# The last product of a hybrid encoder layer: its group of three Strassen products first, its group of four last, and the lower token tiles completed first

### Which function is being tuned?

```python
def rmsnorm(x, w):
    xf = x.astype(jnp.float32)
    y = xf * lax.rsqrt(jnp.mean(xf * xf, axis=-1, keepdims=True) + EPS)
    return (y * w.astype(jnp.float32)).astype(x.dtype)

def reference(x, mem, positions, ...):      # x: (1, 512, 1024) float32
    h = rmsnorm(x, norm_mix)
    # three token mixers (latent attention, gated DeltaNet, memory attention), gated and summed
    x = x + merged @ w_out
    h = rmsnorm(x, norm_ffn)
    gu = h @ ffn_w_gate_up                  # (512, 5632), D_FF = 2816
    x = x + (jax.nn.silu(gu[..., :D_FF]) * gu[..., D_FF:]) @ ffn_w_down   # the last product
    return rmsnorm(x, final_norm)
```

### What was edited?

The three products 2, 3, 6 are made in steps 0 to 10, the four products 1, 4, 5, 7 in steps 11 to 21, with the PSUM banks as the new table gives them. In the two last steps the order is product 1, 4, 5 and then 7, each for both steps. Two of the first three products (2 and 3) are copied out of PSUM by ScalarE and added later; product 6 is added straight from PSUM. Now the quarters of row 1 (tiles 2 and 3) are completed first, then those of row 0 (tiles 0 and 1). Tiles 2 and 3 are stored whole, tiles 0 and 1 in halves. ScalarE scales tile 3 after it has taken the second root.

```diff
-FINAL = [(half, 2 * row + t) for half, row in ((0, 0), (1, 0), (0, 1), (1, 1)) for t in range(2)]
+FINAL = [(half, 2 * row + t) for half, row in ((1, 1), (0, 1), (1, 0), (0, 0)) for t in range(2)]
-FIRST_FOUR, LAST_THREE = (1, 4, 7, 5), (2, 3, 6)
+PRODUCT_BANKS = ({2: 0, 3: 2, 6: 4}, {1: 6, 4: 0, 5: 2, 7: 4})
...
-        factors = lambda s: 4 if s < NP else 3
+        factors = lambda s: 3 if s < NP else 4
         def units_of(s):
-            return [slice(2, 3), slice(0, 2)] if s == STEPS - 1 else [slice(0, factors(s))]
+            return [slice(0, 1), slice(1, 4)] if s == STEPS - 1 else [slice(0, factors(s))]
... sync: the stores
-            for t in (0, 1):
+            for t in (2, 3):
                 sp.wait_ge(y_ready[t], 1)
                 sp.dma_start(ot[t], y_out[t]).then_inc(out_stored, 16)
-            for t in (2, 3):
+            for t in (0, 1):
+                sp.wait_ge(y_left[t], 1)
+                sp.dma_start(ot[t][:, left], y_out[t][:, left]).then_inc(out_stored, 16)
                 sp.wait_ge(y_ready[t], 1)
-                sp.dma_start(ot[t][:, left], y_out[t][:, left]).then_inc(out_stored, 16)
-            for t in (2, 3):
-                sp.wait_ge(y_right[t], 1)
                 sp.dma_start(ot[t][:, right], y_out[t][:, right]).then_inc(out_stored, 16)
... tensor
-                for m, a_unit, w_unit in ((1, 1, 0), (4, 0, 1), (7, 3, 2), (5, 2, 3)) if s < NP else ((2, 1, 0), (3, 0, 2), (6, 2, 1)):
+                for m, a_unit, w_unit in ((2, 1, 0), (3, 0, 2), (6, 2, 1)) if s < NP else ((1, 1, 0), (4, 0, 1), (5, 2, 3), (7, 3, 2)):
                     ins = down_product(s, m, a_unit, w_unit)
-            for m, a_unit, w_unit in ((3, 0, 2), (2, 1, 0)):
+            for m, a_unit, w_unit in ((1, 1, 0), (4, 0, 1), (5, 2, 3)):
                 for s in (STEPS - 2, STEPS - 1):
...
-                    down_product(s, 6, 2, 1, (t,))
+                    down_product(s, 7, 3, 2, (t,))
... scalar
             for s in range(1, STEPS):
                 if s == NP + 1:
-                    stage(0, 4)
-                    stage(1, 7)
+                    stage(0, 2)
+                    stage(1, 3)
...
-                if s == NP + 1:
-                    stage(2, 5)
-                if s == NP + 8:
-                    for n in range(2):
-                        final_squares(n)
             root_tables()
-            for n in (2, 3):
+            for n in range(4):
                 final_squares(n)
-            root("final", small[:, 2, 0:2], small[:, 1, 0:2], 0)
+            root("final", small[:, 2, 2:4], small[:, 1, 2:4], 0)
             for n in (4, 5):
                 final_squares(n)
+
+            def scaled_row(t):
+                A(y_out[t], y_out[t], scale=rstd[:, 32 + t:33 + t]).then_inc(y_ready[t], 1)
+
             act.wait_ge(rstd_final, 1)
             act.wait_ge(xw_ready, 4)
-            for t in range(2):
-                A(y_out[t], y_out[t], scale=rstd[:, 32 + t:33 + t]).then_inc(y_ready[t], 1)
+            scaled_row(2)
             for n in (6, 7):
                 final_squares(n)
-            root("final", small[:, 2, 2:4], small[:, 1, 2:4], 1)
+            root("final", small[:, 2, 0:2], small[:, 1, 0:2], 1)
+            scaled_row(3)
             act.wait_ge(rstd_final, 2)
             act.wait_ge(xw_ready, 6)
-            for t in (2, 3):
-                A(y_out[t][:, 0:512], y_out[t][:, 0:512], scale=rstd[:, 32 + t:33 + t]).then_inc(y_ready[t], 1)
+            for t in (0, 1):
+                A(y_out[t][:, 512:D], y_out[t][:, 512:D], scale=rstd[:, 32 + t:33 + t]).then_inc(y_ready[t], 1)
... vector, inside the steps
-                if s < NP:
+                if NP <= s < STEPS:
                     step_landed(dve, s)
                     d = dw[s % 3]
                     tt(d[:, 0, :], d[:, 0, :], d[:, 3, :], ALU.subtract).then_inc(dw_diff, 1)
...
                 if s == NP + 1:
                     for t in range(2):
-                        take(1, t, (0, 0, 1), (1, 1, 1))
+                        take(6, t, (1, 1, 1))
...
                 if s == NP + 2:
+                    add_staged(0, 2, 1, 0)
+                if s == NP + 3:
                     for t in range(2):
-                        released(dve, ("M", 1, t))
-                    add_staged(0, 4, 0, 0)
-                if s == NP + 3:
-                    add_staged(0, 4, 1, 0)
+                        released(dve, ("M", 6, t))
+                    add_staged(0, 2, 1, 1, -1)
                 if s == NP + 4:
-                    add_staged(1, 7, 0, 0)
+                    add_staged(1, 3, 0, 1)
                 if s == NP + 5:
-                    add_staged(2, 5, 0, 0, -1, x2_ready)
-                if s == NP + 6:
-                    add_staged(2, 5, 0, 1)
+                    add_staged(1, 3, 1, 1)
... vector, after the steps
             for t in range(2):
-                take_part(3, t, 0, 1, 1, x2_ready)
+                take_part(1, t, 1, 1, 1, x2_ready)
             for t in range(2):
-                take(3, t, (1, 1, 1))
-            final_means(0)
+                take(1, t, (0, 0, 1))
             for t in range(2):
-                take_part(2, t, 1, 0, 1, x2_ready)
-            root_of("final", slice(0, 2), rstd[:, 32:34], 0, rstd_final)
+                take_part(4, t, 1, 0, 1, x2_ready)
             for t in range(2):
-                released(dve, ("M", 3, t))
-                take(2, t, (1, 1, -1))
+                released(dve, ("M", 1, t))
+                take(4, t, (0, 0, 1))
+            final_means(1, 0)
             for t in range(2):
-                released(dve, ("M", 2, t))
-                take_part(6, t, 1, 1, 1, x2_ready)
-            final_means(1)
-            root_of("final", slice(2, 4), rstd[:, 34:36], 1, rstd_final)
+                take_part(5, t, 0, 1, 1, x2_ready)
+            root_of("final", slice(2, 4), rstd[:, 34:36], 0, rstd_final)
+            for t in range(2):
+                released(dve, ("M", 4, t))
+                take(5, t, (0, 0, -1))
+            for t in range(2):
+                released(dve, ("M", 5, t))
+                take_part(7, t, 0, 0, 1, x2_ready)
+            final_means(0, 1)
+            root_of("final", slice(0, 2), rstd[:, 32:34], 1, rstd_final)
```

More of the change, by code:

```diff
@@ L281, in psum_uses @@
         use(("u", f), (2 * n + 5) % 8)
-    for group in (FIRST_FOUR, LAST_THREE):
-        for i, m in enumerate(group):
+    for group in PRODUCT_BANKS:
+        for m, b in group.items():
             for t in range(2):
-                use(("M", m, t), 2 * i + t)
+                use(("M", m, t), b + t)
     return uses
@@ L551, in hybrid_encoder_kernel @@
         y_ready = [sem(f"y_ready{t}") for t in range(NT)]
-        y_right = [sem(f"y_right{t}") for t in range(NT)]
+        y_left = [sem(f"y_left{t}") for t in range(NT)]
         xw_ready = sem("xw_ready")
@@ L621, in step_landed @@
         def step_landed(eng, s):
-            eng.wait_ge(dw_landed[s % 3], 16 * sum(3 if i < NP else 2 for i in range(s % 3, s + 1, 3)))
+            eng.wait_ge(dw_landed[s % 3], 16 * sum(2 if i < NP else 3 for i in range(s % 3, s + 1, 3)))
         def step_free(eng, s):
@@ L627, in step_free @@
             elif s - 2 == NP - 1:
-                filled(eng, ("M", FIRST_FOUR[-1], 1))
+                filled(eng, ("M", 6, 1))
             else:
                 eng.wait_ge(step_used, s - 1 - (s - 2 > NP - 1))
-        factors = lambda s: 4 if s < NP else 3
+        factors = lambda s: 3 if s < NP else 4
         def units_of(s):
-            return [slice(2, 3), slice(0, 2)] if s == STEPS - 1 else [slice(0, factors(s))]
+            return [slice(0, 1), slice(1, 4)] if s == STEPS - 1 else [slice(0, factors(s))]
         tile_of = lambda g, d: g if d == 0 else NT - 1 - g
@@ L733, in _ @@
                 sp.dma_start(slot[:, 0, :], w_top[i, :, left]).then_inc(landed, 16)
-                if s < NP:
+                if s >= NP:
                     sp.dma_start(slot[:, 3, :], w_low[i, :, right]).then_inc(landed, 16)
-                pair = (s_low if s < NP else s_top)[i, :, :].rearrange("p (u n) -> p u n", u=2)
+                pair = (s_top if s < NP else s_low)[i, :, :].rearrange("p (u n) -> p u n", u=2)
                 sp.dma_start(slot[:, 1:3, :], pair).then_inc(landed, 16)
             ot = out[0].rearrange("(t p) d -> t p d", p=P)
-            for t in (0, 1):
+            for t in (2, 3):
                 sp.wait_ge(y_ready[t], 1)
                 sp.dma_start(ot[t], y_out[t]).then_inc(out_stored, 16)
-            for t in (2, 3):
+            for t in (0, 1):
+                sp.wait_ge(y_left[t], 1)
+                sp.dma_start(ot[t][:, left], y_out[t][:, left]).then_inc(out_stored, 16)
                 sp.wait_ge(y_ready[t], 1)
-                sp.dma_start(ot[t][:, left], y_out[t][:, left]).then_inc(out_stored, 16)
-            for t in (2, 3):
-                sp.wait_ge(y_right[t], 1)
```

(45 more changed lines are left out.)

### Where does the old version spend its time?

The page is one execution under the profiler, slowest core; times in us unless marked ns, Lnnn a source line. Parts: engine busy times, 40 slices in busy tenths (PEclk is TensorE's granted clock), DMA queues, the critical chain, the costliest instruction groups (busy, mean ns, idle before and its releaser), DMA issues.

```text
span 1039.6 us, 14399 instructions
## 1 busy us (share of the span) xinstructions
PE 1019.1 (98%) x5792; PEld 848.5 (82%) x5792; DVE 578.5 (56%) x771; ACT 408.7 (39%) x592; POOL 220.2 (21%) x293
## 2 busy tenths in 40 slices
PE   8999999999999999999999999999999999999996
PEld 7889898856678999888888888888888888888884
DVE  6785447577757788565251525443333323367786
ACT  6545555655432212543232223442222222235656
POOL 4010000625763331000000001002442223302002
PEclk9999999999999999999999999999999999999999
DMA  9422230000100014135544538527678773336552
GB/s 293 154 83 79 65 128 2 1 2 11 16 17 2 2 43 123 61 101 194 165 150 144 173 121 268 140 81 177 137 166 173 166 176 85 104 111 210 162 186 108
DMA packets 110643, 118.91 MB, mean 114 GB/s; under 512 B 13350, under 2 KB 91634, under 8 KB 110321
## 3 DMA queue, kind: packets, MB, share of 16 engines
q1 hardware_dynamic: 102528, 90.45, 28.8%
q0 software_dynamic: 7888, 27.47, 10.8%
q10 hardware_dynamic: 160, 0.07, 0.0%
HBM read 115.36 MB, written 25.69 MB: 136 GB/s over the span
## 4 chain that ended last, share of the span: by engine, by line
PE 95%; DVE 2%; ACT 1%; issue 1%; DMA 0%; DVEq 0%; ACTq 0%
PE psum L1018 24%; PE psum L1020 24%; PE psum L1019 24%; PE psum L1346 3%; PE psum L1320 2%; PE psum L1418 2%; PE psum L1353 2%; PE psum L1366 1%; PE psum L1445 1%; PE psum L1501 1%; PE psum L1489 1%; PE psum L1306 1%; PE psum L1240 1%; PE psum L1166 1%; PE psum L1187 1%
## 5 line engine op out<-in xcount | busy, mean ns | idle before, releaser
L1018 PE MATMUL psum<-hT_hi,w_hi 128*128 128x512 f32 x704 | 275.1, 391 | 0.5 <-DVE hT_lo L2256 0.5
L1020 PE MATMUL psum<-hT_hi,w_lo 128*128 128x512 f32 x704 | 274.2, 389 | 0.0
L1019 PE MATMUL psum<-hT_lo,w_hi 128*128 128x512 f32 x704 | 274.1, 389 | 0.0
L2206 DVE TENSOR_TENSOR w_lo<-w_raw,w_hi 128x2048 fp32r<-128x2048 f32 (+3 forms) x69 | 143.1, 2074 | 148.5 <-ACT w_hi L1703 148.5
L1703 ACT ACTIVATE w_hi<-w_raw 128x2048 fp32r<-128x2048 f32 (+3 forms) x70 | 119.8, 1711 | 139.3 <-PE psum L1020 125.8
L1018 PEld LDWEIGHTS psum<-hT_hi,w_hi 128*128 128x128 f32 x704 | 132.2, 188 | 27.8 <-issue 0.7
L1020 PEld LDWEIGHTS psum<-hT_hi,w_lo 128*128 128x128 f32 x704 | 132.2, 188 | 27.6
L1019 PEld LDWEIGHTS psum<-hT_lo,w_hi 128*128 128x128 f32 x704 | 132.3, 188 | 27.0
L2206 DVE TENSOR_TENSOR acts<-gate_act,psum 128x512 f32<-128x512 f32 x22 | 15.1, 687 | 99.6 <-PE psum L1020 98.4
L1018 PE MATMUL psum<-w_hi,a_hi 128*128 128x512 f32 x154 | 60.3, 392 | 0.2
L1019 PE MATMUL psum<-w_lo,a_hi 128*128 128x512 f32 x154 | 60.0, 390 | 0.0
(11 more groups left out here) (337 smaller groups left out, 1800.8 us busy)
## 6 DMA issues: line engine op xcount, KB each, us to landing
w_sum<-in_ffn_w_down_dram POOLq DMA_DIRECT2D x32, 704.0 KB, 6.9
w_raw<-in_ffn_w_gate_up_dram SPq DMA_DIRECT2D x44, 512.0 KB
w_raw<-in_w_in_dram SPq DMA_DIRECT2D x21, 1024.0 KB
dw<-w_sum SPq DMA_DIRECT2D x22, 512.0 KB, 4.6
dw<-in_ffn_w_down_dram SPq DMA_DIRECT2D x33, 256.0 KB, 2.9
w_raw<-in_w_out_dram SPq DMA_DIRECT2D x4, 1024.0 KB
x_tok<-in_x_dram SPq DMA_DIRECT2D x4, 512.0 KB, 5.3
w_raw<-in_mem_w_kv_dram SPq DMA_DIRECT2D x2, 1024.0 KB
```

The costliest lines, as they stand in the source:

```text
L1018: pe.matmul(o, s_hi, m_hi, start=first, stop=False)
L1019: pe.matmul(o, s_hi, m_lo, start=False, stop=False)
L1020: return pe.matmul(o, s_lo, m_hi, start=False, stop=last)
L2206: return dve.tensor_tensor(o, a, b, op)
```

### What were the times without the change?

| what | value |
|---|---|
| median of 3 runs (lowest to highest) | 1041.19 us (1040.74 to 1041.21) |
| the profiled execution's own time | 1041.35 us |
| its span | 1039.6 us |
| PE busy | 1019.1 us (98%) |
| PEld, DVE, ACT, POOL busy | 82%, 56%, 39%, 21% |
| share of PE in the chain that ended last | 95% (DVE 2%, ACT 1%, issue 1%) |
| start of the last matmul | 1029.14 us |

### What was predicted before the run?

TensorE was taken to bound the kernel to its last matmul, then VectorE's additions, the second root and the stores. VectorE's 1.0 to 1.3 us, stores' 0.9 and 0.1 for steps of four summed to +2.2: 1043.4 us, range 1041.6 to 1045.2.

### Did it help?

The kernel needs nearly the same time, 0.27% more.

The changed kernel took 1043.78 us (median of 6 runs, 1042.38 to 1046.53) against 1041.18 before: a ratio of 1.0027, 95% interval 1.0017 to 1.0038. It is 2.6 us slower, with an interval of 1.8 to 4.0 us. The profiled execution took 1043.88 us and spans 1041.2.

A forecast was written before the change was run, and what follows sets the result against it.

The forecast's parts named there:

- the sum of +2.2: Whole kernel: later VectorE work, stores and a small allowance for steps of four add 2.2 us, giving 1043.4 us.
- stalls of TensorE: Steps of four: 5.6 us of VectorE work against 5.45 of TensorE; slack absorbs nearly all, 0.1 us added.
- VectorE behind the last rounding: Last steps: larger rounding and remainder plus four more additions, less a 2.72 us earlier start: 1.0 to 1.3 us later.
- VectorE is saturated, "with no idle time to speak of": Before the end: VectorE is busy from 1022.60 until its last addition ends at 1031.97, 2.4 us after TensorE.
- The stores: After the second root: tile 3 is stored with tiles 0 and 1, another 0.5 MB costing 0.5 to 1.7 us, 0.9 taken.
- The prediction's rate of some 300 GB/s: Last stretch of stores: 1.05 MB at 191 GB/s, DMA share 0.51, taken as some 300 GB/s while transfers ran.
- TensorE "makes the same matmuls after the change, so I expect that end to stay": Up to the last matmul: TensorE bounds the kernel, and its end at about 1029.5 us does not move.
- The strongest way to the other side: Earlier tiles, relaxed bank reuse and steps without weight difference remove TensorE stalls, stores overlap: 1040.4 us; no separate chance given.

The follow-up runs named there:

- the first profile: The profiled execution of the changed kernel in the first comparison with the kernel before: 1043.88 us.
- the unchanged "after" kernel: The changed kernel run once more without any edit, compared with the kernel before: 1045.27 us, ratio 1.0041.

### Why was the prediction right?

It said 1043.4 us, with a range of 1041.6 to 1045.2 and 0.52 for slower; measured were 1043.78 us against 1041.18, +2.6 us. Its sign and place held. That the sum of +2.2 came so near is in part luck, since its errors had opposite signs: it took 1.2 us for VectorE (measured 0.8) and 0.9 for the stores (0.7), but 0.1 for stalls of TensorE (0.5 to 0.8), and had nothing for what lies outside the span (about 0.45).

The main cause of the loss is that more work stands behind the last rounding of weights than its earlier start pays for. Counted from the last matmul of the gate/up product, the profiled end came 1.92 us later: 0.79 us from VectorE's and its partners' work between the last rounding and the second root, 0.67 from the stores behind it, and 0.46 from stalls of TensorE ahead of it.

**VectorE behind the last rounding: right, somewhat smaller.** The prediction set four more additions of 0.68 us and a larger last rounding against a start 2.72 us earlier, and got +1.0 to +1.3 us. Measured are 16.90 us from the last rounding to the second root instead of 13.39, +3.51 - 2.72 = +0.79. The mechanism was tested in both directions: four more additions in the kernel before moved its second root by 1.97 us and its time by 2.14; four fewer in the changed kernel moved its second root by 0.96 us.

**That VectorE is saturated, "with no idle time to speak of": wrong.** That is why neither number is 2.7. The first root begins with a small operation of VectorE on 128 x 2 numbers. It took 0.76 us before and 0.75 after, and ended each time within 0.02 us of GpSimd's last product with the final weights, 5.11 us of GpSimd work in the changed kernel. With GpSimd's products cut to one column the same operation took 0.15 us and the second root came 0.59 us earlier. An operation that a row shows as busy can be waiting. The Trainium skill has the rule on its page "SBUF — State Buffer", section "SBUF: two separate sides": VectorE and GpSimd share one pair of ports, held for a whole instruction, and an operation of VectorE with two inputs in SBUF is blocked by a GpSimd operation that reads SBUF and started first. The runs agree: the small operation has two such inputs, and it ended with GpSimd at 1027.14 and 1027.12 us before, at 1032.14 and 1032.13 in the run with four additions fewer, and fell to 0.15 us once GpSimd was done. The additions read one input from PSUM and kept their 0.68 us beside GpSimd. Since the wait is there before and after, 0.6 us each, it is no part of the loss; it hid how much the additions weigh. With the additions and GpSimd's work both taken away, the second root came 1.72 us earlier.

**The stores: right, in the lower part of its bounds.** The prediction gave 0.5 to 1.7 us for 1.57 MB instead of 1.05 MB behind the second root and took 0.9. Measured is +0.67 in the profile. With tile 3 scaled and stored early in the changed kernel, the time from root to end fell from 5.89 to 5.27 us (5.22 before); with tile 1 stored late in the kernel before, it rose from 5.22 to 5.83 and the whole kernel took 0.67 us more, 1041.64. ScalarE scales tile 3 while VectorE makes the second root, and its store is issued 0.08 us behind the root (1035.39 us against 1035.31), where the first store of before came 0.78 us behind it; this is why the cost is less than the 1.4 us that 0.52 MB take at the 381 GB/s of 1038 to 1040 us. The prediction's rate of some 300 GB/s was too low: its own row, 191 GB/s at a DMA share of 0.51, gives 375.

**TensorE "makes the same matmuls after the change, so I expect that end to stay": the step that was off.** The prediction gave 0.1 us for stalls, and placed them where staged additions meet steps of four. None appeared there. They came at the two places where the rounding and the remainder of a step have only a step of three products to hide behind. At the second step of the last product the gap between two starts grew from 0.51 to 0.64 us. Ahead of step 11, the first with four products, it grew from no gap of note (0.28 before, at the change of groups) to 0.65, since 1.92 us of rounding and 2.29 us of remainder do not fit into the 4.08 us of a step of three. And VectorE's queue has the weight difference of step 12 ahead of that remainder, and the load that the difference needs is issued late: at 959.95 us in the first profile, where VectorE was ready for it at 965.15 and idled 0.84 us. The gap follows its landing. It is 0.64 us in the profiles in which the difference began 42.4 to 42.9 us behind the last gate/up matmul, and 0.79, 1.06, 1.34 and 1.50 us where it began at 43.3, 43.5, 43.8 and 44.0. The seven profiles that leave this step as the change made it show 0.65, 0.64, 1.34, 1.06, 0.64, 1.50 and 0.79 us; less the pace of 0.23 that is 0.72 us lost on average, against 0.05 before. With the rounding in two pieces and the difference behind the remainder, the gap closed, the last matmul came 0.43 us and the second root 0.39 us earlier. With the average stall in place of that of the first profile, the terms give 0.13 + 0.67 + 0.79 + 0.67 = 2.3 us up to the end of the span.

**Outside the span: a term that the prediction did not have.** In 99 executions of the kernel before, with tile 1 stored late and with four more additions among them, the time exceeds the span by 1.7 to 1.8 us every time. In 12 of the changed kernel it exceeds it by 1.8 to 3.0 us, 2.2 on average: about 0.45 more. In the three profiles with the largest excess, 2.7, 3.0 and 2.5 us, the last transfer of the profile's kind "instruction" ends 3.0, 3.3 and 2.8 us behind the span, 0.3 more than the excess each time; in the three profiles with the order of before no transfer ends behind it. With the stall ahead of step 11 taken away the profile has none there either, and the excess is 1.9 us. With this the terms give 2.4 to 2.7 us, against 2.6 measured. That these transfers hold up the end is read from this agreement, and no run took them away.

**The strongest way to the other side, 1040.4 us,** was that relaxed use of banks and steps without a weight difference take stalls away. The stall at the change of groups, 0.05 us before, was too small to give anything back, and the gap at the start of the last product grew.

Two things stay open. The terms were seen not to add: with tile 3 early and two additions fewer, the last addition came 1.28 us earlier and the second root not at all, because ScalarE's 2.19 us of scaling now held up the squares; so a share given to one term holds only with the others in place. And no run shows why seven of the eight profiles with the changed order of products have transfers of instructions behind the end, and the three with the order of before have none.

### What carries over to other kernels?

When a group of products is moved to the end, count what follows its last matmul on every other engine, the earlier start against the added work, and do not take the matmuls' end for granted. Look at the first long step behind a short one, where the preparation of the long step has only the short one's time. In an in-order queue an operation that waits for a later load must not stand ahead of one that TensorE needs sooner. Before calling an engine saturated, look at small operations with long durations: they may be waits for a partner. And compare the time with the span: where the two move apart, look at the transfers behind the last instruction.

### What did the runs show of the hardware that was not expected?

- An operation of VectorE on 128 x 2 numbers, all in SBUF, took 0.15 us alone and 0.75 to 0.92 us when GpSimd was in a 128 x 512 product, and ended with that product within 0.02 us.
- Transfers of the kind "instruction", of 8 and 16 KB, began 1.0 and 2.1 us behind the last instruction of the changed kernel, and its time exceeded its span by 2.7 us instead of 1.7.
- In an execution of the unchanged "after" kernel the granted clock fell to half, 1.2 GHz, for a stretch around 220 us, long before the change acts, and the last product began 3.3 us later. The windows of that execution:

```profile
210.00:215.00 5.00, 4.17 (x26) 2.94 (x25) 2.14 (x4) 4.52 (x9) 0.00 (x0) 1.00 0.00 0
215.00:220.00 5.00, 4.06 (x14) 1.80 (x13) 4.97 (x8) 2.26 (x7) 0.00 (x0) 0.90 0.02 3
220.00:225.00 5.00, 5.00 (x25) 2.73 (x24) 1.86 (x3) 1.46 (x4) 1.23 (x2) 0.50 0.00 0
225.00:230.00 5.00, 5.00 (x38) 3.54 (x37) 3.36 (x5) 3.76 (x9) 3.14 (x4) 0.91 0.00 0
```

TensorE had idled about 0.9 us in each of the two windows from 210 to 220 (4.17 and 4.06 busy of 5.00); the profile before has the same busy times there and kept the full clock, 2.4 GHz. The same fall, with the clock at 0.50 from 220 to 225 us and the last product 3.6 us later, is in two more profiles of the changed kernel: that with four additions left out, and that with GpSimd's work cut as well. Three executions of the kernel before took 1044.4 to 1044.6 us, with a mean clock of 0.993 where its others have 0.995 to 0.998; none of the three was profiled.
